# Output projection pieces behind the next step's scores in TensorE's order

## The chip, the cores and the metric

The kernel runs on one core of one Trainium2 chip. The metric is the device time of one execution in microseconds (us), the median of several runs. PE is TensorE, DVE VectorE, ACT ScalarE, POOL GpSimd and SP SyncE. Each engine executes its own instructions in order and waits for the others by semaphores.

## The reference

One transformer block on 512 tokens of width 1024. The first half is a mixer with 16 heads of three kinds (A: four differential heads with two score maps each; B: six heads over blocks of keys, which with this length see every earlier key; C: six sliding-window heads), an output projection, a gate and the residual. The second half is an expert layer with product keys, and a last normalisation.

```python
h = rmsnorm(x, norm1_g[l]) * (1.0 + sc1) + sh1
x = x + g1 * mixer(h, w_in[l], w_out[l], lam, lam_init, subln_g[l], sinks[l])
h = rmsnorm(x, norm2_g[l]) * (1.0 + sc2) + sh2
x = x + g2 * peer_ffn(h, peer_wq[l], peer_keys[l], peer_u[l], peer_v[l])
...
# end of the mixer
o = jnp.concatenate([oa.reshape(B, S, A_V_W), ob.reshape(B, S, B_W), oc.reshape(B, S, C_Q_W)], axis=-1)
return jnp.einsum('bse,ed->bsd', o, w_out)
```

## The kernel before

The tokens lie in four tiles of 128 (0 to 3). Attention is cut into 64 jobs, each one head for one query tile, in groups: kind C for tiles 0 to 3, kind A for tiles 0 to 3, then kind B for tiles 0 to 3 (jobs 40 to 63, six a tile). B is the last kind that a tile's output needs, so `TILE_END` is 45, 51, 57 and 63.

Every engine has its own loop over steps J, written out by hand; nothing plans the order at run time. TensorE's begins at L864. Step J issues, in this order:

- the scores of job J + 2 (`scores`, L727), which go to banks S0 and S1. For kinds B and C an even step issues the scores of two jobs and an odd step none. A scores matmul waits until DVE has read the bank's last contents (`soft_in`, L2055, with the distance penalty, recorded at L2067).
- in steps 0 to 39 a part of the input projection,
- the transposes of job J's probabilities (`transpose_probs`, L744, recorded at L753), which wait for ACT's exp (L1561); ACT copies them out (L1569),
- the product with the values of job J - 1 (`pv`, L756, recorded at L773),
- pieces of the output projection and the transposes that stand beside them, at the end of the step.

The output projection uses numbers split in a high and a low part: three matmuls of 512 columns for each 128 rows of `w_out` and each half of the output (`out_passes`, L790, recorded at L794, L795, L799). A token tile needs 48 matmuls, in pieces. Tile 0 has six: the rows of the C heads, nine matmuls for each half, in steps 41 and 43, and the rest in steps 49 to 52 (nine, six, nine, six). Tile 1 has four of twelve, in steps 55 to 58. Tile 2 has three, of 15, 15 and 18, in steps 61 to 63. Tile 3 is projected after the loop. A tile's rows are transposed one step before its first late piece (`o_columns_first` and `o_columns`, L830 and L784), ACT copies the high part to `oT` (L1576, L1582) and DVE makes the low part `oT_lo` (`o_low`, L2172). In these steps ACT also rounds the rows of `w_out` (`out_high`, L1603) and DVE subtracts to get their low part (`out_low`, L2166), from step 39 to 46.

What follows a tile's projection is on DVE: `add_mixer` for each half at 7 and 8 steps after the tile's end (L2132, L2135), `norm_in` and `norm_out` (L2141, then L2149 and L2152, which write the normalised rows `h2`), the square root between them on POOL (L1390). TensorE transposes these rows in two halves 10 and 11 steps after the tile's end (`h2_columns`, L841, recorded at L847): tile 0 in steps 55 and 56, tile 1 in steps 61 and 62. They wait for `h2`, and for their bank. ACT copies them to `h_hi` (L1610), and DVE's `h_low` (L2158) makes the low part and frees the bank. At the end of a step the pieces of the projection come first and `h2_columns` after them. In step 62 the early transposes of tile 3's rows (`o_columns_last`, L854) follow.

After the loop come the rest of tile 3's projection, the first projections to expert queries (L977 to L979), and the transposes of tile 3's normalised rows; from there DVE chooses the keys (L2257 onward) while TensorE computes the queries and then the expert layer.

Of the kernel before, what the change touches and what calls it, by code (L numbers as in the profile page):

```python
# [9 lines left out]
NT = S // P  # L10
# [56 lines left out]
TILE_END = [LAST[8 + i] for i in range(NT)]  # L67
# [107 lines left out]
def peer_block_kernel(nc, x, c_col, norm1_col, w_ada, b_ada, w_in, w_out, lam_vecs, subln_row, sinks_row,  # L175
# [4 lines left out]
    with ctx:  # L180
# [3 lines left out]
        def sem(name):  # L184
            return ctx.enter_context(nc.semaphore(name))
# [165 lines left out]
        s_wohi, s_wolo, s_othi = sem("w_out_hi_ready"), sem("w_out_lo_ready"), sem("o_hi_ready")  # L351
# [155 lines left out]
        def key_tiles(i, j):  # L507
            return range(max(0, i - 1), i + 1) if plan[j][0] == "C" else range(i + 1)

        def jobs_of(J):  # L510

            if plan[JOBS[J][1]][0] == "A":
                return [J]
            return [J, J + 1] if J % 2 == 0 else []
# [4 lines left out]
        C_TILES, AB_TILES = (5, 6, 7), ((4,), (0, 1, 2, 3))  # L519
# [57 lines left out]
        def _(pe):  # L577
            def take(b, key):

                if fillings[b]:  # L580
                    pe.wait_ge(free[b], fillings[b])
                fillings[b] += 1
                turn[key] = (b, fillings[b])
                return bank[b]

            def emptied(key):

                b, n = turn[key]
                pe.wait_ge(free[b], n)
# [3 lines left out]
            def take_side(key):  # L593

                b = side["next"]
                side["next"] = "G" if b == "S2" else "S2"
                side["open"] = b
                return take(b, key)
# [128 lines left out]
            def scores(J):  # L727

                maps = []
                for a in jobs_of(J):  # L730
                    i, j = JOBS[a]
                    for m, at in enumerate(plan[j][1]):
                        n = FIRST_MAP[a] + m
                        take(f"S{n % 2}", ("s", n))
                        maps.append((n, at, i, key_tiles(i, j)))
                    for n in NEEDS.get(a, ()):
                        emptied(("qk", n))
                for n, (qt, kk, part, rows), i, kt in maps:
                    b = f"S{n % 2}"
                    pe.matmul(bank[b][:, 0:len(kt) * P], qkT[part:part + rows, qt, i * P:i * P + P],  # L740
                              qkT[part:part + rows, kk, kt[0] * P:(kt[-1] + 1) * P],
                              start=True, stop=True).then_inc(full[b], 1)

            def transpose_probs(J):  # L744
                i, j = JOBS[J]
                b = f"T{J % 2}"
                ps = take(b, ("pT", J))
                if plan[j][0] == "A":
                    pe.wait_ge(s_comb, sum(plan[JOBS[a][1]][0] == "A" for a in range(J + 1)))
                else:  # L750
                    pe.wait_ge(s_exp, FIRST_MAP[J] + 1)
                for n, kt in enumerate(key_tiles(i, j)):
                    mm = pe.transpose(ps[:, n * P:n * P + P], Sb[:, FIRST_MAP[J] % 6, n * P:n * P + P], ident[:, :])  # L753
                mm.then_inc(full[b], 1)
# [32 lines left out]
            def o_high_ready(key):  # L787
                pe.wait_ge(s_othi, O_KEYS.index(key) + 1)

            def out_passes(ps, half, tiles, hi_of, lo_of, start, stop, low_keys):  # L790

                at = slice(half * 512, half * 512 + 512)
                for n, k in enumerate(tiles):
                    pe.matmul(ps[:, :], hi_of(k), out_hi(k, half), start=(start and n == 0), stop=False)  # L794
                    pe.matmul(ps[:, :], hi_of(k), wo_lo[k][:, at], start=False, stop=False)  # L795
                for key in low_keys:
                    emptied(key)
                for k in tiles:
                    mm = pe.matmul(ps[:, :], lo_of(k), out_hi(k, half), start=False, stop=(stop and k == tiles[-1]))  # L799
                return mm  # L800
# [7 lines left out]
            def out_proj(i, first, last):  # L808

                for half in range(2):  # L810
                    tiles = range(max(first - half * KD, 0), min(last - half * KD, KD))
                    if not tiles:
                        continue
                    low_keys = [("oT", i, 0), ("oT", i, 1)] if half == 0 and tiles[0] == 0 else []
                    for key in low_keys:
                        o_high_ready(key)
                    if tiles[0] == 0:
                        take_side(("y", i, half))
                    b = turn[("y", i, half)][0]
                    mm = out_passes(bank[b], half, tiles, o_high_of, o_low_of, tiles[0] == 0, tiles[-1] == KD - 1,  # L820
                                    low_keys)
                    if tiles[-1] == KD - 1:
                        mm.then_inc(full[b], 1)
# [9 lines left out]
            def out_proj_first(half, tiles, low_keys, first=False, last=False):  # L833
                if first:
                    take_side(("y", 0, half))
                b = turn[("y", 0, half)][0]
                mm = out_passes(bank[b], half, tiles, o_high_of, o_low_of, first, last, low_keys)
                if last:
                    mm.then_inc(full[b], 1)
# [17 lines left out]
            def out_proj_last(half, tiles, low_keys, first=False, last=False):  # L857
# [3 lines left out]
                if last:  # L861
                    mm.then_inc(full[b], 1)

            for J in range(-2, N + 1):  # L864
                if J + 2 < N:
                    scores(J + 2)
                if 0 <= J < len(PARTS):
                    for n, part in PARTS[J]:
                        if n in V_PLACE:
                            project_v(n, part)  # L870
                        else:
                            project(n, part)
                if 0 <= J < N:
                    transpose_probs(J)
                if 1 <= J <= N:
                    pv(J - 1)
                if J % 5 == 0 and 5 <= J <= 30:
                    mod_row(5 + J // 5, f"O{(GROUP_OF[J - 1] + 1) % 2}")

                since = J - TILE_END[0]  # L880
                if since == -6:
                    o_columns_first(C_TILES)
                if since == -4:
                    o_high_ready(("oT_first", C_TILES[0]))
                    pe.wait_ge(s_wolo, 3)
                    out_proj_first(0, C_TILES, [("oT_first", C_TILES[0])], first=True)
                if since == -2:
                    out_proj_first(1, C_TILES, [], first=True)
                if since == 3:
                    emptied(("o", 2 * NT))  # L890

                    for tiles, b in zip(AB_TILES, (f"T{(J + 1) % 2}", "O0")):
                        o_columns_first(tiles, b)
                if since == 4:
                    pe.wait_ge(s_wolo, 8)
                    for tiles in AB_TILES:
                        o_high_ready(("oT_first", tiles[0]))
                if 4 <= since < 8:
                    out_proj_first((since - 4) // 2, ((0, 1, 2), (3, 4))[since % 2],
                                   [("oT_first", tiles[0]) for tiles in AB_TILES] if since == 4 else [],  # L900
                                   last=(since % 2 == 1))
                for i in reversed(range(1, NT - 1)):
                    since = J - TILE_END[i]
                    if since == 3:
                        o_columns(i)
                    if 4 <= since < 8 and i < NT - 2:
                        out_proj(i, 4 * since - 16, 4 * since - 12)
                    if 4 <= since <= 6 and i == NT - 2:
                        out_proj(i, (0, 5, 10)[since - 4], (5, 10, 16)[since - 4])

                for i in reversed(range(NT - 2)):
                    if 10 <= J - TILE_END[i] < 12:
                        h2_columns(i, J - TILE_END[i] - 10, f"O{(2 * NT + i + 1) % 2}")
                if J == N - 2:
                    for b, tiles in EARLY_O:
                        o_columns_last(b, tiles)
# [135 lines left out]
            for phase, blocks in enumerate(PHASES):  # L1052
# [9 lines left out]
                for tb in blocks:  # L1062
                    for b in range(GB // 4):
# [9 lines left out]
                        i = BESIDE[tb] + b // 4  # L1073
# [1630 lines left out]
```

## Time and profile before

| | |
|---|---|
| median of 3 runs | 1521.2 us (1520.54 to 1522.17) |
| profiled execution, its own time | 1523.7 us |
| its span | 1521.9 us |
| mean granted TensorE clock over the span | 0.996 of full speed |
| PE busy | 98% of the span |
| DVE busy | 83% |
| ACT busy | 47% |

The span is the time from the first to the last instruction of the profiled execution; its own time is measured as for the other runs. Matmuls overlap their neighbours, so the duration of one is longer than what it adds: a matmul of 512 columns is recorded with 0.39 us and its neighbours start 0.23 us apart. Idle time stands in brackets behind an instruction, with what ended it. The granted clock of a window is a mean, 1.00 being the upper level of 2.4 GHz and 0.50 the lower of 1.2 GHz. The last steps of the attention lie between 212 us (step 40) and 286 us (step 64).

### The profile page before, as it was taken

The numbers are of one execution on the slowest core, as the hardware profiler recorded it, in microseconds if no ns is written. First come the engines' busy times: TensorE is split into PE (matmuls) and PEld (weight loads), VectorE is DVE, ScalarE is ACT, GpSimd is POOL, SyncE is SP. The second block draws the span as 40 slices with busy tenths as digits, with TensorE's granted clock in tenths as the row PEclk, the third lists the DMA queues.
The fourth block names the chain that finished last, engine by engine and source line by source line (L and its number), as shares of the span: only waits on it lengthen the run. The fifth ranks groups of instructions, "written<-read, shape, count | busy, mean of one in ns | idle before, by whom it ended". The sixth has DMA issues, their size and how long they took to land.

```text
span 1521.9 us, 24327 instructions
## 1 busy us (share of the span) xinstructions
PE 1485.8 (98%) x8276; PEld 1325.0 (87%) x8276; DVE 1270.7 (83%) x2491; ACT 713.5 (47%) x1411; POOL 621.2 (41%) x511
## 2 busy tenths in 40 slices
PE   5999999999999999999999999999999999999998
PEld 4887777888999999999989999999999988888886
DVE  6788665689999989898678888888999988888876
ACT  4444553233345747576554344444444444443344
POOL 1121300033461424253356555556767655555301
PEclk9999999999999999999999999999999999999999
DMA  9854320122355879899999999999999999999962
GB/s 360 296 175 155 144 79 1 40 100 90 106 186 181 281 230 297 276 300 301 318 362 378 354 359 355 364 339 369 396 385 389 369 371 411 383 380 391 346 243 104
DMA packets 164147, 417.14 MB, mean 274 GB/s; under 512 B 12745, under 2 KB 70217, under 8 KB 163921
## 3 DMA queue, kind: packets, MB, share of 16 engines
q1 hardware_dynamic: 95984, 244.88, 45.1%
q0 software_dynamic: 41472, 151.01, 26.3%
q10 hardware_dynamic: 26594, 20.05, 4.1%
q8 instruction: 49, 0.80, 0.2%
q14 instruction: 48, 0.39, 0.1%
HBM read 376.57 MB, written 38.80 MB: 273 GB/s over the span
## 4 chain that ended last, share of the span: by engine, by line
PE 79%; DVE 13%; DMA 3%; issue 1%; SPq 1%; ACT 1%; POOL 0%; ACTq 0%; DVEq 0%; POOLq 0%
PE bank_S L1092 17%; PE bank_O L1030 14%; PE bank_T L1092 11%; PE bank_S L1030 9%; PE bank_G L1092 6%; PE bank_T L1070 5%; PE bank_O L773 2%; DMA u_raw<-in_u_t 2%; PE bank_S L740 2%; DVE mod_acc L2294 2%; DVE mod_acc L2264 2%; DVE v_sb L2270 1%; DVE v_sb L2257 1%; DVE si L2276 1%; DVE si L2263 1%
## 5 line engine op out<-in xcount | busy, mean ns | idle before, releaser
L1725 ACT ACTIVATE v_hi<-v_raw 128x1024 fp32r<-128x1024 f32 x124 | 131.5, 1061 | 284.6 <-PE bank_G L1092 272.2
L1694 ACT ACTIVATE u_hi<-u_raw 128x1024 fp32r<-128x1024 f32 x128 | 135.4, 1058 | 207.8 <-PE bank_O L1030 104.9
L2575 DVE TENSOR_TENSOR v_lo<-v_raw,v_hi 128x1024 fp32r<-128x1024 f32 x124 | 152.1, 1227 | 86.6 <-ACT v_hi L1725 63.4
L1430 POOL DMA_INDIRECT row<-in_peer_v,stage x128 | 176.4, 1378 | 42.2 <-issue 38.1
L1030 PE MATMUL bank_S<-h_hi,u_hi 128*128 128x352 f32 x576 | 191.7, 335 | 1.4 <-ACT a_act L1745 1.3
L1430 POOL DMA_INDIRECT row<-in_peer_u,stage x128 | 145.4, 1136 | 103.9 <-POOL stage L1426 98.2
L1030 PE MATMUL bank_S<-h_lo,u_hi 128*128 128x352 f32 x576 | 184.9, 323 | 0.0
L2565 DVE SCALAR_TENSOR_TENSOR y<-row,wgt,y 128x1024 f32<-128x1024 f32 x128 | 164.2, 1283 | 0.0
L2591 DVE SCALAR_TENSOR_TENSOR row<-row,h 128x1024 f32<-128x1024 f32 x128 | 156.2, 1221 | 0.0
L1030 PE MATMUL bank_O<-h_lo,u_hi 128*128 128x352 f32 x448 | 144.7, 325 | 0.0
L1030 PE MATMUL bank_O<-h_hi,u_hi 128*128 128x352 f32 x448 | 143.8, 322 | 0.0
L1426 POOL COPY stage<-eidx 128x1 uint32<-128x1 uint32 (+1 forms) x128 | 78.3, 612 | 149.6 <-DVE y L2565 126.5
L1092 PE MATMUL bank_S<-v_hi,w_hi 128*128 128x512 f32 x372 | 125.1, 390 | 1.4 <-DVE w_lo L2555 1.4
L1092 PE MATMUL bank_S<-v_hi,w_lo 128*128 128x512 f32 x372 | 124.7, 389 | 0.0
L1092 PE MATMUL bank_S<-v_lo,w_hi 128*128 128x512 f32 x372 | 124.7, 389 | 0.0
L1030 PEld LDWEIGHTS bank_S<-h_hi,u_hi 128*128 128x128 f32 x576 | 108.7, 189 | 2.5 <-ACT a_act L1745 2.3
L1030 PEld LDWEIGHTS bank_S<-h_lo,u_hi 128*128 128x128 f32 x576 | 109.0, 189 | 0.0
L1413 POOL TENSOR_TENSOR u_lo<-u_raw,u_hi 128x1024 fp32r<-128x1024 f32 x23 | 55.1, 2396 | 126.1 <-ACT u_hi L1694 126.1
L1070 PE MATMUL bank_T<-hot_i,ones_of 128*128 128x128 f32 x768 | 101.5, 275 | 1.2 <-DVE hot_i L2474 0.8
L1070 PEld LDWEIGHTS bank_T<-hot_i,ones_of 128*128 128x128 f32 x768 | 97.6, 191 | 2.5 <-issue 1.3
L2465 DVE TENSOR_TENSOR ones_of<-bank_S,numbers 128x768 f32<-128x768 f32 x96 | 91.4, 953 | 8.8 <-PE bank_T L1070 6.7
L1092 PE MATMUL bank_T<-v_hi,w_hi 128*128 128x512 f32 x248 | 96.6, 389 | 0.0
(450 smaller groups left out, 3773.1 us busy)
## 6 DMA issues: line engine op xcount, KB each, us to landing
u_raw<-in_u_t SPq DMA_DIRECT2D x128, 512.0 KB
v_raw<-in_peer_v SPq DMA_DIRECT2D x128, 512.0 KB
g_in<-gates SPq DMA_DIRECT2D x32, 768.0 KB
ada_late<-in_w_ada SPq DMA_DIRECT2D x8, 2048.0 KB, 8.4
gates<-g_out SPq DMA_DIRECT2D x8, 2048.0 KB, 10.1
spill<-a_act ACTq DMA_DIRECT2D x64, 176.0 KB
a_act<-spill SPq DMA_DIRECT2D x16, 704.0 KB
w_raw<-in_w_in SPq DMA_DIRECT2D x20, 512.0 KB, 4.0
```

Of the source, the lines that this page charges most:

```text
L1030: mm = pe.matmul(ps[:, 0:DX], u, h[:, k, GT * P:S - XT], start=(n == 0), stop=(n == 3 * KD - 1))
L1070: mm = pe.matmul(ps[:, tok * P:tok * P + P], ones_of[B % 3][:, tok, :], hot_i[B % 3][:, tok, :], start=True, stop=True)
L1092: mm = pe.matmul(y_bank[t][half][:, :], w[pair][:, q, tt], v[:, q, half * 512:half * 512 + 512], start=(first and n == 0), stop=False)
L1413: pool.tensor_tensor(u_lo[c % 2], by_k(u_raw[:, c % 2, :]), by_k(u_hi[c % 2][:, :]).bitcast(f32), ALU.subtract).then_inc(s_ulo, 1)
L1426: pool.tensor_copy(stage[:, place:place + 1], eidx[:, bass.ds(n, 1)]).then_inc(s_stg, 1)
L1430: pool.indirect_dma_start(rows[slot][:, :], None, table[:, :], bass.IndirectOffsetOnAxis(stage[:, place:place + 1], 0))\
L1694: act.activation(u_hi[c % 2][:, :], u_raw[:, c % 2, :], ACT.Copy).then_inc(s_uhi, 1)
L1725: act.activation(v_hi_end[:, i % TAIL, :] if end else v_hi[:, c % 2, :], v_raw[c % 4][:, :], ACT.Copy)\
L2465: dve.tensor_tensor(ones_of[B % 3][:, :, :], iota_p.unsqueeze(1).to_broadcast([P, 4 + ON_SCALAR, P]), known.unsqueeze(2).to_broadcast([P, ...
L2565: dve.scalar_tensor_tensor(out=y0, in0=by_k(rows[2 * place + 1][:, :]), scalar=wgt[:, q], in1=y0, op0=ALU.mult, op1=ALU.add).then_inc(s_ac ...
L2575: dve.tensor_tensor(lo[:, q, :], v_raw[c % 4][:, :], hi[:, q, :].bitcast(f32), ALU.subtract)\
L2591: dve.scalar_tensor_tensor(out=rows[2 * place][:, :], in0=rows[2 * place][:, :], scalar=1.0, in1=h2[:, 0, :], op0=ALU.mult, op1=ALU.mult, ...
```

## The change

Every piece of the output projection of tiles 0, 1 and 2 leaves the end of its step J and is issued in step J + 1, directly behind the scores that this step issues, and in front of its input projection parts, its transposes and its product with the values. The waits that stood before the pieces move with them. The transposes at the end of a step (`o_columns_first`, `o_columns`, `h2_columns`, `o_columns_last`) stay where they were. Other engines' programs are unchanged.

```diff
@@ -861,9 +861,34 @@
+            def projections(since, i):
+
+                if i == 0:
+                    if since == -4:
+                        o_high_ready(("oT_first", C_TILES[0]))
+                        pe.wait_ge(s_wolo, 3)
+                        out_proj_first(0, C_TILES, [("oT_first", C_TILES[0])], first=True)
+                    if since == -2:
+                        out_proj_first(1, C_TILES, [], first=True)
+                    if since == 4:
+                        pe.wait_ge(s_wolo, 8)
+                        for tiles in AB_TILES:
+                            o_high_ready(("oT_first", tiles[0]))
+                    if 4 <= since < 8:
+                        out_proj_first((since - 4) // 2, ((0, 1, 2), (3, 4))[since % 2],
+                                       [("oT_first", tiles[0]) for tiles in AB_TILES] if since == 4 else [],
+                                       last=(since % 2 == 1))
+                elif i < NT - 2:
+                    if 4 <= since < 8:
+                        out_proj(i, 4 * since - 16, 4 * since - 12)
+                elif 4 <= since <= 6:
+                    out_proj(i, (0, 5, 10)[since - 4], (5, 10, 16)[since - 4])
+
             for J in range(-2, N + 1):
                 if J + 2 < N:
                     scores(J + 2)
+                for i in reversed(range(NT - 1)):
+                    projections(J - 1 - TILE_END[i], i)
                 if 0 <= J < len(PARTS):
...
@@ -880,33 +905,15 @@
                 if since == -6:
                     o_columns_first(C_TILES)
-                if since == -4:
-                    o_high_ready(("oT_first", C_TILES[0]))
-                    pe.wait_ge(s_wolo, 3)
-                    out_proj_first(0, C_TILES, [("oT_first", C_TILES[0])], first=True)
-                if since == -2:
-                    out_proj_first(1, C_TILES, [], first=True)
...
-                if since == 4:
-                    pe.wait_ge(s_wolo, 8)
-                    for tiles in AB_TILES:
-                        o_high_ready(("oT_first", tiles[0]))
-                if 4 <= since < 8:
-                    out_proj_first((since - 4) // 2, ((0, 1, 2), (3, 4))[since % 2],
-                                   [("oT_first", tiles[0]) for tiles in AB_TILES] if since == 4 else [],
-                                   last=(since % 2 == 1))
                 for i in reversed(range(1, NT - 1)):
                     since = J - TILE_END[i]
                     if since == 3:
                         o_columns(i)
-                    if 4 <= since < 8 and i < NT - 2:
-                        out_proj(i, 4 * since - 16, 4 * since - 12)
-                    if 4 <= since <= 6 and i == NT - 2:
-                        out_proj(i, (0, 5, 10)[since - 4], (5, 10, 16)[since - 4])
```

## Rows read from the trace of the kernel before

**Rows 1.** The profile's page: PE's busy time, and the chain that ended last by engine.

```profile
PE 1485.8 (98%) x8276; PEld 1325.0 (87%) x8276; DVE 1270.7 (83%) x2491; ACT 713.5 (47%) x1411; POOL 621.2 (41%) x511
...
PE 79%; DVE 13%; DMA 3%; issue 1%; SPq 1%; ACT 1%; POOL 0%; ACTq 0%; DVEq 0%; POOLq 0%
```

**Rows 2.** Windows: busy us (instructions) of PE, PEld, DVE, ACT, POOL; PEclk; DMA share, GB/s.

```profile
212.00:222.00 10.00, 9.84 (x57) 6.92 (x55) 7.27 (x22) 7.36 (x21) 2.95 (x1) 1.00 0.26 100
222.00:226.00 4.00, 2.41 (x18) 1.57 (x16) 3.93 (x9) 3.40 (x10) 0.00 (x0) 1.00 0.00 0
226.00:230.00 4.00, 4.00 (x19) 3.04 (x20) 2.58 (x8) 1.90 (x8) 0.00 (x0) 0.57 0.01 4
230.00:246.00 16.00, 16.00 (x97) 12.18 (x96) 8.93 (x23) 6.97 (x21) 0.55 (x1) 1.00 0.00 0
246.00:250.00 4.00, 3.42 (x17) 2.49 (x15) 3.96 (x7) 1.22 (x4) 0.00 (x0) 1.00 0.00 0
250.00:310.00 60.00, 60.00 (x353) 51.41 (x353) 37.25 (x62) 20.48 (x43) 4.92 (x4) 1.00 0.10 36
460.00:500.00 40.00, 37.38 (x237) 36.28 (x236) 38.45 (x61) 22.62 (x34) 9.02 (x7) 1.00 0.61 197
```

**Rows 3.** Timeline of PE, steps 41 to 48 (start us, us, work, idle before).

```profile
214.47 0.47 PE L794 MATMUL bank_G<-wo_hi,oT 128*128 128x512 f32 x1
...
216.72 0.49 PE L740 MATMUL bank_S<-qkT 64*128 64x128 f32 x4
...
223.18 0.41 PE L753 MATMUL bank_T<-ident,Sb 128*128 128x128 f32 x2 [0.40 <-ACT Sb L1561]
...
224.78 0.41 PE L753 MATMUL bank_T<-ident,Sb 128*128 128x128 f32 x2 [0.96 <-ACT Sb L1561]
...
225.96 1.09 PE L740 MATMUL bank_S<-qkT 64*128 64x256 f32 x4 [0.23 <-DVE low L2067]
```

**Rows 4.** Timeline of DVE, the scores of steps 44 and 46.

```profile
217.25 0.29 DVE L2067 CUSTOM_DVE_ANT_0 Sb<-bank_S,dist 128x128 f32<-128x128 f32 x1 [0.74 <-PE bank_S L740]
...
221.15 0.42 DVE L2067 CUSTOM_DVE_ANT_0 Sb<-bank_S,dist 128x256 f32<-128x256 f32 x1 [1.12 <-issue]
```

**Rows 5.** Timeline of ACT, from step 44's copy to step 47's exp.

```profile
221.32 0.28 ACT L1569 ACTIVATE pT<-bank_T 128x128 f32<-128x128 f32 x1 [0.72 <-PE bank_T L753]
...
224.04 0.50 ACT L1561 ACTIVATE Sb<-Sb,low 128x256 f32<-128x256 f32 x1
```

**Rows 6.** Timeline of PE, steps 55 and 56.

```profile
247.09 0.47 PE L794 MATMUL bank_G<-wo_hi,oT 128*128 128x512 f32 x1 [0.58 <-DVE oT_lo L2172]
...
250.04 0.66 PE L847 MATMUL bank_O<-ident,h 128*128 128x128 f32 x4
...
255.50 0.60 PE L847 MATMUL bank_O<-ident,h 128*128 128x128 f32 x4
```

**Rows 7.** Timeline of DVE, from group 9's output to tile 0's low half.

```profile
240.32 0.19 DVE L2110 RECIPROCAL rden<-den 128x6 f32<-128x6 f32 x1
...
248.76 1.23 DVE L2152 TENSOR_TENSOR h<-h,sh_row 128x1024 f32<-128x1024 f32 x1
...
254.03 0.69 DVE L2158 TENSOR_TENSOR h_lo<-bank_O,h_hi 128x512 fp32r<-128x512 f32 x1
```

**Rows 8.** The waits from 205 to 305 us (total us, times, longest).

```profile
PEld bank_O L847 <- DVE h L2152: 0.4, 1, 0.4
```

**Rows 9.** Timeline of PE, steps 61 and 62.

```profile
270.87 0.47 PE L794 MATMUL bank_G<-wo_hi,oT 128*128 128x512 f32 x1
...
274.38 0.60 PE L847 MATMUL bank_O<-ident,h 128*128 128x128 f32 x4
```

**Rows 10.** Timeline of DVE, the last operation on tile 1's rows.

```profile
272.55 1.23 DVE L2152 TENSOR_TENSOR h<-h,sh_row 128x1024 f32<-128x1024 f32 x1
```

**Rows 11.** Timeline of DVE, the last tile's second low half.

```profile
310.20 0.69 DVE L2158 TENSOR_TENSOR h_lo<-bank_T,h_hi 128x512 fp32r<-128x512 f32 x1 [0.29 <-ACT h_hi L1610]
```

**Rows 12.** Timeline of PE, the last tile's transposes.

```profile
307.39 1.04 PE L847 MATMUL bank_T<-ident,h 128*128 128x128 f32 x8
```
## The prediction

> **What bounds the kernel now.** I read the page first: PE is busy 98% of the span and the chain that ended last is 79% PE work [rows 1]. TensorE executes in order, so the change can gain only where PE is idle or its clock is down, and every new idle gap on PE is lost in full unless something later has slack. The windows over the attention steps in question show where that is [rows 2]: from 212 to 222 us PE is idle 0.16 us; from 222 to 226 it works 2.41 of 4 us; from 226 to 230 it is busy all the time, but at a mean granted clock of 0.57; then it is full and at clock 1.00 to 246; 0.58 us is missing from 246 to 250; from 250 to 310 nothing is missing. So the pool from which this change can draw is 1.59 us of idle time, the clock's fall (4 us at 0.57 instead of 1.00, so 4 x 0.43 = 1.7 us), and 0.58 us: 3.9 us in all, 0.26% of the span.
>
> **What moves.** There are 13 pieces: six of token tile 0 (steps 41, 43, 49 to 52), four of tile 1 (steps 55 to 58), three of tile 2 (steps 61 to 63). Each leaves the end of its step and stands in the next step, behind scores if that step issues any. Scores of these heads are issued in pairs in even steps, and the last pair goes out at step 61 or before, so only six pieces (of steps 41, 43, 49, 51, 55, 57) really change places with scores. No matmul is added or removed, and SP's and POOL's queues are untouched: the loads they issue wait for things that keep their order. But the end of a step holds something else: the transposes of the normalised rows of the tile two before, `h2_columns`, in steps 55, 56 (tile 0) and 61, 62 (tile 1), and in step 62 the early transposes of the last tile. These stay where they are, so the change puts them in front of the pieces of steps 55, 56, 61 and 62. That is the part I expect to decide.
>
> **Front, steps 42 to 48: little gain.** The scores of 44 and 46 now come 2.25 us (one piece of nine matmuls, 214.47 to 216.72) earlier [rows 3]. DVE takes them earlier: it sat idle before them (0.74 and 1.12 us [rows 4]). But two of the three idle gaps of PE, 0.40 and 0.96 us, are the transposes of steps 46 and 47 waiting for ACT's exps [rows 3]. ACT works in order: the copy of step 44's transposes at 221.32 after 0.72 us of idle, then w_out copy, exp, copy, w_out copy, exp, back to back to 224.04 [rows 5]. That train starts when PE delivers step 44's transposes, and they still stand behind both the scores and the piece: the order of those two does not move them. So both gaps stay. Only the third gap can go, 0.23 us before the scores at 225.96, which wait for DVE's read of the scores bank [rows 3] and DVE, which had 1.12 us to spare before step 46's scores, gets there earlier. With 0.1 us of small gaps before the piece at 214.47 I take a gain of 0.3 us (the 212 to 222 window misses 0.16 in all). Bounds: nothing, and all of 1.59 + 1.7 = 3.3 us if the gaps closed and the clock held. I stay near the lower end because the two exp waits are 1.36 of the 1.59 us.
>
> The pieces of steps 49 to 52 stand in a stretch without a gap; exchanging two blocks there costs and gives 0. Their waits for the weights' low parts and for the transposed rows can only be met more easily one block later.
>
> **Steps 55 and 56: a new wait.** Before, PE ends step 54's probabilities product at 247.09 - 0.58 = 246.51 us, waits 0.58 us for DVE, does the twelve matmuls of tile 1's first piece from 247.09 to 250.04 (2.95 us), then the transposes of tile 0's rows at 250.04 [rows 6]. The rows come from DVE, whose last operation on them runs from 248.76 for 1.23 us, to 249.99 [rows 7]: the weight load of the transposes had already waited 0.4 us for it [rows 8]. The piece was the cover, exactly long enough. Without it PE stands from 246.51 to 250.04, 3.53 us in place of 0.58: +2.95 us, and it does the piece afterwards. Can DVE be earlier? It is busy without a pause from 240.32 (group 9's output, which PE's product releases) to 249.99 [rows 7], and its earlier scores lie before that, where it was idle. So no. The second half's transposes (step 56) need a bank that DVE frees at 254.03 + 0.69 = 254.72 [rows 7]; PE reached them at 255.50 [rows 6], with scores, products and a piece of twelve matmuls behind the first half's; after the change as many blocks, of the same sizes, lie between, so these stay covered, by 0.8 us.
>
> **Steps 61 and 62: the same again.** PE starts tile 2's first piece, 15 matmuls, at 270.87 and the transposes of tile 1's rows at 274.38 [rows 9]. DVE ends those rows at 272.55 + 1.23 = 273.78 [rows 10]; that chain hangs on tile 2's transposes and, before them, on the last piece of tile 1, which both keep their distance to it. Without the cover PE stands from 270.87 to 273.78: +2.9 us. The transposes of step 62 and the last tile's early ones find their data long ready: 0.
>
> **The clock.** It fell to its lower level, 1.2 of 2.4 GHz, at about 226 us, after four microseconds in which PE was idle 1.59 us in three gaps; it did not fall from 460 to 500 us, where 2.62 us are idle over forty [rows 2]. The new gaps, 3.5 and 2.9 us each in one piece, are larger and denser than the first, so I expect a fall after each. One fall costs up to 1.7 us [rows 2]; if it begins while PE still waits, that part is free. I take 1.7 and 1.3, between bounds 0 and 1.7 each. The Trainium skill ("TensorE: Matmul & The Clock Gate", section "Why this matters for your kernels") ties the return to the lower clock to a single long idle gap between bursts of matmuls; by it the longer of the two new gaps would bring a fall and the shorter one may not, and the sum would be 1.3 us less. The trace does not agree with that, as its clock fell after three gaps of at most 0.96 us.
>
> **Does it reach the end?** PE has no idle time from 250 to 310. From 310 DVE's selection of keys is the chain; it begins with the last tile's low half at 310.20 [rows 11], behind transposes that PE reaches at 307.39 by its own order [rows 12]. So a delay of PE moves DVE's chain as well, and nothing that is paced by time alone waits there. All of it passes.
>
> **Sum.** -0.3 + 2.95 + 2.9 + 1.7 + 1.3 = +8.55, taken as +8.6 us. The profiled execution's span is 1521.9 us, its own time 1523.7; the median of the runs is 1521.2, 2.5 us less than the profiled time, which is a property of the profiled execution and not of the stretch. I add the difference to the median: 1529.8 us, +0.56%. No measurement of this kernel tells less than about 0.2%, 3 us, from no change.
>
> **Rivals.**
> (a) The two waits, but the clock holds through them or falls once: for it, it held over the scattered gaps after 460 us; against it, the fall at 226. -0.3 + 5.85 + 0 to 1.7 = +5.6 to +7.3, 1526.8 to 1528.5 us. Chance 0.25.
> (b) The front closes as well: ACT's exps of 46 and 47 come over 1 us earlier and the clock does not fall at 226, while the two waits and their clock cost what I forecast: 5.85 + 3.0 - 3.3 = +5.55 us, 1526.8 us. For it: little idle time has to go before the clock holds. Against: the order of ACT's train. Chance 0.12.
> (c) No change: the rows for the transposes are ready when PE arrives, because DVE's chain before 249.99 shortens, and the front gives its 0.3: 1520.9 to 1522 us. It needs DVE 3.5 us earlier though it is busy without a pause for 9.7 us. Chance 0.05.
> (d) Faster: the front decides. Its gaps close and the clock holds, -3.3 us, and also the 0.58 us before tile 1's piece goes: 1521.2 - 3.9 = 1517.3 us. The point from which this decides is that the two waits together cost under 3.3 us; by [rows 6 to 10] they cost 5.85 before any clock. Chance 0.03.
> The forecast itself has 0.55.
>
> **How the numbers follow.** The forecast's own range is 1528.5 to 1531 (the clock's 3.0 give or take 0.4, the front's 0 to 0.3, and some 0.8 us for the measurement, whose runs lie 1.6 us apart). (a) and (b) reach down to 1526.8, less a microsecond for the measurement; I go to 1525.0, since both can come together in part. Above, one more stall (bank freed late in step 56, under 1 us) gives 1532.0. That leaves (c), (d) and tails outside. Slower by over 0.2%: forecast, (a), (b), 0.91; within: 0.06; faster: 0.03.
>
> **What would show it.** In the profile after: step 55's transposes of `h` on PE with some 3.5 us idle before them, released by DVE's last operation on `h`; those of step 61 with 2.9 us; the piece of twelve matmuls behind the scores of 58; a granted clock below 1 after each; the gaps before the transposes of 46 and 47 still there; PE full otherwise. I am wrong if PE shows no wait on `h`, if the clock at 226 us holds, or if PE's delay at 300 us is 5 us or more and the end shows less.

## The result and the profile after

The changed kernel took 1530.36 us (median of 6 runs, 1528.55 to 1532.06) against 1521.18 us before (6 runs, 1520.16 to 1522.17). The ratio is 1.0055 with a 95% interval from 1.0045 to 1.0065: slower by 8.4 us, 6.8 to 9.9. The forecast was 1529.8.

The profiled execution of the changed kernel took 1529.78 us, with a span of 1528.0. Lines behind L863 have other numbers there: 7 more for the engines' programs that follow TensorE's, so DVE's last operation on the normalised rows is L2159 in place of L2152, and ACT's exp L1568 in place of L1561. First the waits of the changed kernel from 205 to 315 us (engine, line, waited for: us in total, times, longest):

```profile
PEld bank_O L847 <- DVE h L2159: 6.7, 2, 3.7
...
PE bank_O L847 <- DVE h L2159: 6.3, 2, 3.5
...
PE bank_T L753 <- ACT Sb L1568: 1.4, 2, 1.0
```

Both waits for the normalised rows are there, 6.3 us together, where before there was 0.4 us on a weight load [rows 8]. The two waits for ACT's exps are as long as they were [rows 3]. Next the timeline of PE at both places:

```profile
244.07 0.83 PE L773 MATMUL bank_O<-v_sb,pT 128*128 128x128 f32 x6
...
248.43 0.66 PE L847 MATMUL bank_O<-ident,h 128*128 128x128 f32 x4 [3.52 <-DVE h L2159]
249.01 1.38 PE L740 MATMUL bank_S<-qkT 64*128 64x512 f32 x4
...
255.50 0.60 PE L847 MATMUL bank_O<-ident,h 128*128 128x128 f32 x4
...
272.74 1.06 PE L773 MATMUL bank_O<-v_sb,pT 128*128 128x128 f32 x8
276.62 0.73 PE L847 MATMUL bank_O<-ident,h 128*128 128x128 f32 x4 [2.83 <-DVE h L2159]
```

The product of job 54 (issued in step 55) is followed by 3.52 us of idle time where 0.58 stood [rows 6], and that of job 60 by 2.83 us where none stood [rows 9]. The second half's transposes, at 255.50, wait for nothing. The scores at 249.01 took 1.38 us; the same form takes 1.13 at full clock (at 259.80). DVE, for which PE waits, ends the rows at 247.15 + 1.23 us and has no idle time on the way there from group 9's output:

```profile
238.69 0.19 DVE L2117 RECIPROCAL rden<-den 128x6 f32<-128x6 f32 x1 [2.03 <-PE bank_O L773]
...
245.83 1.28 DVE L2156 SCALAR_TENSOR_TENSOR h<-x_sb,rstd,a_row 128x1024 f32<-128x1024 f32 x1
247.15 1.23 DVE L2159 TENSOR_TENSOR h<-h,sh_row 128x1024 f32<-128x1024 f32 x1
...
252.65 0.69 DVE L2165 TENSOR_TENSOR h_lo<-bank_O,h_hi 128x512 fp32r<-128x512 f32 x1
```

DVE now waits 2.03 us for PE's product ahead of group 9's output, where before it had no idle time [rows 7]. This slack lies in front of the wait for that product, so it did not bring the rows forward against PE's work. The bank for the second half's transposes is free at 252.65 + 0.69 = 253.34, 2.2 us before PE reaches them. The windows (busy us and instructions of PE, PEld, DVE, ACT, POOL; granted clock; DMA share, GB/s) show the clock:

```profile
226.00:230.00 4.00, 3.56 (x23) 2.42 (x23) 3.32 (x12) 2.58 (x9) 0.00 (x0) 1.00 0.00 0
...
246.00:250.00 4.00, 1.57 (x8) 0.72 (x8) 3.10 (x4) 0.88 (x2) 0.00 (x0) 0.97 0.00 0
250.00:254.00 4.00, 4.00 (x12) 2.96 (x11) 2.77 (x7) 0.31 (x2) 0.00 (x0) 0.60 0.00 0
...
277.00:281.00 4.00, 4.00 (x13) 3.17 (x12) 0.69 (x1) 1.30 (x3) 0.00 (x0) 0.57 0.01 4
```

Two falls behind the two waits; and none from 226 to 230, where the profile of before had its one [rows 2].

**A local measure.** Whole runs of this kernel spread by some microseconds, so beside the ratio I use one stretch of each trace: from the start of the last matmul of the input projection, in step 39, ahead of everything the change touches, to the start of the last tile's transposes of normalised rows, behind it. In the profile of before:

```profile
210.22 0.39 PE L693 MATMUL bank_G<-h_hi,w_in_lo 128*128 128x512 f32 x1
```

to 307.39 [rows 12], 97.2 us. In the changed kernel:

```profile
210.05 0.39 PE L693 MATMUL bank_G<-h_hi,w_in_lo 128*128 128x512 f32 x1
...
314.75 1.04 PE L847 MATMUL bank_T<-ident,h 128*128 128x128 f32 x8
```

104.7 us. That is 7.5 us more than the profile of before.

### The profile page after: what moved, and what is told of

Its sections match the earlier page's. It is cut to its first block, busy times and chain, and to the rows that moved or that the text cites. A ratio compares the mean times of both kernels' runs of the same rounds, so it can differ in the third digit from the quotient of the medians.

```text
span 1528.0 us, 24327 instructions
## 1 busy us (share of the span) xinstructions
PE 1486.7 (97%) x8276; PEld 1325.8 (87%) x8276; DVE 1271.5 (83%) x2491; ACT 713.8 (47%) x1411; POOL 621.5 (41%) x511
## 4 chain that ended last, share of the span: by engine, by line
PE 78%; DVE 15%; DMA 3%; issue 1%; ACT 1%; SPq 1%; POOL 1%; ACTq 0%; DVEq 0%; POOLq 0%
PE bank_S L1099 17%; PE bank_O L1037 14%; PE bank_T L1099 11%; PE bank_S L1037 8%; PE bank_G L1099 6%; PE bank_T L1077 5%; PE bank_O L773 2%; PE bank_S L740 2%; DVE mod_acc L2301 2%; DVE mod_acc L2271 2%; DVE v_sb L2277 1%; DVE v_sb L2264 1%; DMA u_raw<-in_u_t 1%; DVE si L2283 1%; DVE si L2270 1%
## 5 line engine op out<-in xcount | busy, mean ns | idle before, releaser
L1077 PE MATMUL bank_T<-hot_i,ones_of 128*128 128x128 f32 x768 | 101.5, 275 | 0.8 <-ACT hot_i L1805 0.8
L1099 PE MATMUL bank_T<-v_lo,w_hi 128*128 128x512 f32 x248 | 96.5, 389 | 0.0
```

What stands on the lines that cost most here:

```text
L1077: mm = pe.matmul(ps[:, tok * P:tok * P + P], ones_of[B % 3][:, tok, :], hot_i[B % 3][:, tok, :], start=True, stop=True)
L1099: mm = pe.matmul(y_bank[t][half][:, :], w[pair][:, q, tt], v[:, q, half * 512:half * 512 + 512], start=(first and n == 0), stop=False)
```

## The experiments

Seven further kernels ran, one of them twice, and the kernel before was profiled twice more. The diffs are against the changed kernel. "Stretch" is the measure above, from one profile each; the ratio is to the kernel before on the same chip, with its 95% interval. Lines behind the edit have other numbers in each kernel, so go by the names: L2165 is `h_low` in one and the last operation on `h` in another.

| kernel | stretch, us | clock falls in it | ratio |
|---|---|---|---|
| before, first profile | 97.2 | 1 (at 226) | 1 |
| before, second profile | 96.3 | 0 | |
| before, third profile | 96.2 | 0 | |
| the change | 104.7 | 2 | 1.0055 [1.0045, 1.0065] |
| tile 0's pieces moved alone | 95.7 | 0 | 1.0001 [0.9992, 1.0010] |
| tile 1's alone | 100.6 | 1 | 1.0036 [1.0024, 1.0048] |
| tile 2's alone | 100.9 | 1 | 1.0027 [1.0016, 1.0038] |
| transposes of h ahead, pieces not behind scores | 107.3 | 2 | 1.0072 [1.0058, 1.0085] |
| the change with filled waits | 101.5 | 0 | 1.0038 [1.0023, 1.0053] |
| the change with the transposes of h behind the pieces | 94.9 | 0 | 0.9988 [0.9979, 0.9997] |
| the same again | 94.9 | 0 | 0.9993 [0.9984, 1.0002] |
| and the piece of step 43 behind the transposes | 94.0 | 0 | 0.9981 [0.9972, 0.9990] |

**Tile 0's pieces alone.** The seven pieces of tiles 1 and 2 are issued where they were:

```diff
                 for i in reversed(range(NT - 1)):
-                    projections(J - 1 - TILE_END[i], i)
+                    since = J - 1 - TILE_END[i]
+                    if i == 0:
+                        projections(since, i)
...
+                for i in reversed(range(NT - 1)):
+                    since = J - TILE_END[i]
+                    if not (i == 0):
+                        projections(since, i)
```

> Only the six pieces of token tile 0 go behind the next step's scores; the seven pieces of tiles 1 and 2 stay at the end of their steps, so they still cover the transposes of the normalised rows. Theory (the waits for those rows cost, and nothing else does): no wait of PE on h, and the front gain alone, 0.3 us where the clock still falls at about 226 us and 1.6 to 2 us where it holds as in the profile of the change: 1519.2 to 1521.0. Rival (putting pieces behind scores costs by itself, because everything behind a piece comes later): slower than before by at least 2 us.

Measured: a ratio of 1.0001, no wait on h, a stretch 0.5 us under the two profiles of before that have no fall of the clock. The median, 1521.27 us, lies 0.3 above the range expected, beside 1521.96 for before on that chip. Tile 0's pieces cost nothing behind scores; the rival falls for them.

**The transposes of h ahead of the pieces, and nothing else.** The pieces stay in their step, but behind `h2_columns` and `o_columns_last`:

```diff
-                for i in reversed(range(NT - 1)):
-                    projections(J - 1 - TILE_END[i], i)
...
                 if J == N - 2:
                     for b, tiles in EARLY_O:
                         o_columns_last(b, tiles)
+                for i in reversed(range(NT - 1)):
+                    projections(J - TILE_END[i], i)
```

> No piece is moved behind scores. Instead, inside the steps 55, 56, 61 and 62, the transposes of the normalised rows (and the last tile's early ones) are issued before the piece of the same step. Theory: both waits appear, 3.5 us in place of 0.6 and 2.8 us in place of 0, so +5.8 us, and one fall of the clock after each, +1.7 each, beside the old fall at 226 us which stays: +9.2 us, about 1530.4. Rival (the scores' place decides): within 1 us of before, 1520.5 to 1522.

Measured: 1.0072, +11.1 us of stretch over these two profiles of before. The order against these transposes is enough to make the kernel slower, with no score moved. It came out 1.9 us dearer than I expected, and the waits on L847 name what I had missed:

```profile
PE bank_O L847 <- DVE h L2159: 6.4, 2, 3.5
...
PE bank_O L847 <- DVE h_lo L2165: 2.0, 1, 2.0
```

The second half's transposes wait 2.0 us for their bank, which DVE frees with `h_low`. DVE reads the scores of jobs 58 and 59 before that, and here those scores stand behind the delayed piece; in the changed kernel they stand in front of it. DVE in this kernel:

```profile
253.90 0.69 DVE L2074 CUSTOM_DVE_ANT_0 Sb<-bank_S,dist 128x512 f32<-128x512 f32 x1 [5.47 <-PE bank_S L740]
...
256.04 0.69 DVE L2165 TENSOR_TENSOR h_lo<-bank_O,h_hi 128x512 fp32r<-128x512 f32 x1
```

DVE was idle 5.47 us before it got them, where in the changed kernel it was idle 1.34. So there the new place of the scores saves about 2 us that the order of the transposes alone would cost. The old fall at 226 us, which I expected to stay, was missing.

**Tiles 1 and 2, each alone.** The condition above with `i == 1` and with `i == 2`.

> Only the four pieces of tile 1 go behind the next step's scores; tile 0's and tile 2's stay. Theory: the first wait alone, about 3.5 us on h in step 55 in place of 0.6, with a fall of the clock behind it, and none in step 61 where tile 2's piece covers: 2.9 + 1.7 = +4.6 us, about 1526. Rival (the two waits are one delay that is passed on, so that one alone costs as much as both): 1530.

> Only the three pieces of tile 2 go to the next step, where no scores are left to issue: in their case nothing changes but the place against the transposes of h. Theory: the second wait alone, 2.8 us in step 61, with or without a fall of the clock: +2.8 to +4.5 us, 1524 to 1526. Rival (only the first wait matters): within 1 us of before.

The waits of tile 1's kernel, from 205 to 315 us:

```profile
PE bank_O L847 <- DVE h L2165: 3.5, 1, 3.5
```

and of tile 2's:

```profile
PE bank_O L847 <- DVE h L2165: 2.8, 1, 2.8
```

One wait each, of the lengths of the changed kernel, and one fall of the clock each. Against 96.2 us the stretches are +4.4 and +4.7 us (0.2 above the range expected for tile 2), and tile 0's is -0.5; they add up to +8.6, and the change has 104.7 - 96.2 = +8.5. So the costs add up, and both rivals fall: one wait alone does not cost as much as both, and the second matters too.

**The waits filled with matmuls.** Work that nothing uses keeps PE busy while it would wait:

```diff
                     if 10 <= J - TILE_END[i] < 12:
+                        if J - TILE_END[i] == 10:
+                            b = side["next"]
+                            pe.wait_ge(free[b], fillings[b])
+                            for _ in range((13, 11)[i]):
+                                pe.matmul(bank[b][:, :], out_hi(0, 0)[:, 0:P], wo_lo[0][:, 0:512], start=True, stop=True)
                         h2_columns(i, J - TILE_END[i] - 10, f"O{(2 * NT + i + 1) % 2}")
```

> The change, with 13 and 11 matmuls of 512 columns on weights already loaded, into a bank that the next piece overwrites, issued ahead of the two waits; they compute nothing that is used. They fill about 3.0 of 3.5 us and 2.5 of 2.8 us of the idle time. Theory (idle time and the clock that falls after it are two separate costs): both falls of the clock are gone, the ends of the waits stay where they are, so 3.4 us less than the change, about 1527. Rival (the falls cost nothing on the path): the same as the change, 1530.4, or later by what the fillers overrun.

The timeline of PE at the first wait, and the windows behind both:

```profile
244.45 3.24 PE L924 MATMUL bank_G<-wo_lo,wo_hi 128*128 128x512 f32 x13 [0.47 <-DVE oT_lo L2184]
247.53 0.63 PE L847 MATMUL bank_O<-ident,h 128*128 128x128 f32 x4
```

```profile
250.00:256.00 6.00, 6.00 (x35) 5.11 (x34) 2.80 (x8) 1.79 (x4) 0.00 (x0) 1.00 0.00 0
...
276.00:282.00 6.00, 6.00 (x39) 5.29 (x38) 1.22 (x4) 2.70 (x7) 0.00 (x0) 1.00 0.00 0
```

Both falls are gone and the stretch is 101.5: 3.2 us less than the change (3.4 expected), the price of two falls. What is left, 101.5 - 96.2 = 5.3 us, is the two waits without the clock (2.94 + 2.83 = 5.8) less tile 0's 0.5.

**The kernel before, profiled twice more.** No edit.

> The kernel before, unchanged, looked at again: is the fall of the clock at 226 us there each time? In the profile of the transposes ahead of the pieces it was missing although the scores stood where they stand before. Theory (the fall hangs on chance where the idle time is near what brings it, and the change did not remove it): missing in this look or the next; without it the stretch from the last matmul of the input projection to the last tile's transposes is about 95.5 us in place of 97.2. Rival (the scores' place holds the clock): a fall in both looks, 97.2 us in both.

> A second look at the kernel before, with the same expectations: by the theory the fall at 226 us comes and goes between looks, by the rival it is there in both.

The windows of the second profile, and its waits behind 225 us:

```profile
222.00:226.00 4.00, 2.41 (x17) 1.65 (x18) 3.93 (x9) 3.41 (x11) 0.00 (x0) 1.00 0.00 0
226.00:230.00 4.00, 3.45 (x24) 2.60 (x25) 3.38 (x10) 3.02 (x11) 0.00 (x0) 1.00 0.00 0
```

```profile
225.87 0.70 PE L740 MATMUL bank_S<-qkT 64*128 64x256 f32 x4 [0.22 <-DVE low L2067]
...
227.61 0.33 PE L830 MATMUL bank_T<-ident,o_tile 128*128 128x128 f32 x1 [0.22 <-DVE o_tile L2112]
...
228.70 0.44 PE L753 MATMUL bank_T<-ident,Sb 128*128 128x128 f32 x2 [0.33 <-DVE oT_lo L2172]
```

PE is busy 2.41 of the 4 us, exactly as in [rows 2], and the clock stays at 1.00. The third profile is the same. The stretch is 96.3 and 96.2: the fall had cost 1.0 us, not 1.7. Without it PE runs into two waits that the slow clock had hidden, 0.22 and 0.33 us (3.45 busy of 4 us from 226 to 230, where it was busy all the time).

**The transposes of h behind the pieces.** They move along:

```diff
                 for i in reversed(range(NT - 1)):
                     projections(J - 1 - TILE_END[i], i)
+                for i in reversed(range(NT - 2)):
+                    if 10 <= J - 1 - TILE_END[i] < 12:
+                        h2_columns(i, J - 1 - TILE_END[i] - 10, f"O{(2 * NT + i + 1) % 2}")
...
-                for i in reversed(range(NT - 2)):
-                    if 10 <= J - TILE_END[i] < 12:
-                        h2_columns(i, J - TILE_END[i] - 10, f"O{(2 * NT + i + 1) % 2}")
```

> The change, but the transposes of the normalised rows move with the pieces: they too leave the end of their step and are issued in the next step behind scores and piece, so the piece covers them again. Theory: the two waits on h are gone, no fall of the clock after 240 us, the front gain of 0.3 to 2 us stays: 1519.2 to 1521.0. Rival (pieces behind scores cost by themselves): at least 3 us slower than before.

> The kernel with the transposes of h behind the pieces once more, beside the next kernel on the same chip. Theory: the stretch to the last tile's transposes is 94.9 us again, 1.4 us under the two looks at before (96.2), so about 0.999 of before, 1520 to 1521. Rival (the gain was the spread of the runs): within 0.3 us of 96.2 in the trace.

PE at the start of step 56 (scores, the piece, then the transposes), at the time at which the changed kernel stands idle:

```profile
244.79 1.13 PE L740 MATMUL bank_S<-qkT 64*128 64x512 f32 x4
245.85 0.50 PE L794 MATMUL bank_G<-wo_hi,oT 128*128 128x512 f32 x1
...
248.71 0.60 PE L847 MATMUL bank_O<-ident,h 128*128 128x128 f32 x4
```

No wait, no fall, and the 0.58 us before this piece are gone too, because the scores of jobs 58 and 59 now stand between its inputs and it. The stretch is 94.9 both times, 1.4 us under 96.2. In the runs the gain shows once (0.9988, interval below 1) and once not (0.9993, its interval reaches 1.0002); 1.4 us is 0.09%.

**The piece of step 43 behind step 44's transposes and product**, on top of that:

```diff
                 for i in reversed(range(NT - 1)):
-                    projections(J - 1 - TILE_END[i], i)
+                    if (i, J - 1 - TILE_END[i]) != (0, -2):
+                        projections(J - 1 - TILE_END[i], i)
...
                 if 1 <= J <= N:
                     pv(J - 1)
+                if J - 1 - TILE_END[0] == -2:
+                    projections(-2, 0)
```

> As the kernel with the transposes of h behind the pieces, but tile 0's second piece (of step 43, issued in step 44) stands behind step 44's transposes and values product in place of in front of them. Theory of the front (the gaps before the transposes of steps 46 and 47 stay because ACT's train of w_out copies and exps starts from step 44's transposes, which stood behind the piece): the train starts 0.8 us earlier, the gaps of 0.40 and 0.97 us shrink to at most 0.5 us together, and the stretch is 94.0 us in place of 94.9. Rival (ACT is bound by something before it, or DVE's exponents come too late): gaps and stretch unchanged within 0.2 us.

PE and, below it, ACT at the front:

```profile
218.90 0.30 PE L753 MATMUL bank_T<-ident,Sb 128*128 128x128 f32 x1 [0.30 <-ACT Sb L1571]
...
222.44 0.44 PE L753 MATMUL bank_T<-ident,Sb 128*128 128x128 f32 x2
...
223.59 0.41 PE L753 MATMUL bank_T<-ident,Sb 128*128 128x128 f32 x2 [0.49 <-ACT Sb L1571]
```

```profile
220.15 0.27 ACT L1579 ACTIVATE pT<-bank_T 128x128 f32<-128x128 f32 x1
...
222.85 0.51 ACT L1571 ACTIVATE Sb<-Sb,low 128x256 f32<-128x256 f32 x1
```

The copy of step 44's transposes starts at once in place of after 0.72 us of idle time [rows 5], the gap at step 46 is gone and that at step 47 is 0.49 us; one of 0.30 us appeared at step 44. The stretch is 94.0 us, 0.85 less. This version is the fastest here: 0.9981 of before, 1519.56 us against 1522.16 on the same chip. Its interval overlaps those of the version that it builds on, so between these two only the trace decides.

## Why the prediction was right, and where its steps were not

- **The two waits** were the decisive step and came out as worked: 3.52 us in place of 0.58 (+2.94, forecast +2.95) and 2.83 us in place of none (forecast +2.9). The pieces of tile 1 alone bring about the first, those of tile 2 the second, and the order against the transposes alone both; with that order undone they are gone.
- **The second half's transposes** stayed covered, as forecast, but by 2.2 us and not 0.8: the scores, in front of the delayed piece, let DVE reach `h_low` earlier. That the cover hung on the scores was not in the forecast; the kernel with the piece in front of them has the wait of 2.0 us.
- **The clock behind the waits**: forecast 1.7 and 1.3, measured 3.2 together by the filled kernel. Their split was not as forecast: by the kernels with one wait each, the first fall cost 4.42 - 2.96 = 1.5 us and the second 4.66 - 2.82 = 1.8, an estimate from one profile each (the stretch above 96.2 us, less the wait). Nor did a part of either fall under the wait: the granted clock was 1.00 up to 249 us, with PE at work again from 248.43, and 1.00 up to 277 us, with PE at work from 276.62. The Trainium skill ("TensorE: Matmul & The Clock Gate", "Why this matters for your kernels") would have the longer gap bring a fall and the shorter perhaps not; in the changed kernel both brought one, so rival (a) is out.
- **The front** gave 0.5 us, by tile 0's pieces alone, against 0.3 forecast. The wait of 0.22 us before the scores went, as forecast, and so did that of 0.22 us at L830, which the first profile of before did not show. The gaps of 0.40 and 0.97 us before the transposes of steps 46 and 47 stayed for the reason given, ACT's train behind step 44's transposes: where those were put ahead of the piece, the gaps shrank.
- **The fall at 226 us was the step that failed.** I read it as a property of the kernel ("after four microseconds in which PE was idle 1.59 us"), left it in place on both sides and priced a fall by it at 1.7 us. It comes and goes between executions of the same program, in one of three profiles of before. The first two gaps stand in eleven of the profiles here, six of them with the third gap as well, and the clock fell in one, the profile of before that I worked from. There it cost 1.0 us. What decides it stays open. The forecast named a clock that holds at 226 us as a sign of being wrong, and in the changed kernel it held. The error did not show in the sum, because the forecast kept the fall on both sides, and it was absent from two of the three profiles of before as well: that is luck. It also accounts for 1.0 of the 2.5 us between profile and median, which I had put down to the profiled execution and not to the stretch. Rival (b) had the clock hold at 226 because the front closes; it held with the front open.
- **It reaches the end.** The stretch grew by 8.5 us over a profile of before without the fall, the median grew by 9.2, and the ratio gives 8.4.

Forecast +8.6; by the parts -0.5 + 2.94 + 2.83 + 3.2 = +8.5. The front and the clock were each 0.2 us off, in opposite directions. That the median came within 0.6 us of the forecast is closer than six runs that spread over 3.5 us can tell.

## What to carry to other kernels

When a block is moved, list what stood behind it on its engine as well as what stood in front: a block of matmuls can be the cover for a wait that does not show in the profile. Compare the end of the work that the instructions behind the block need with the end of the block. Here the first wait gave a sign, 0.4 us on the weight load; the second, covered with 0.6 us to spare (273.78 against 274.38), gave none. Move the waiting instructions along with their cover and the same change gains 1.4 us in place of losing 8.5. For effects of a few microseconds, compare one stretch between two fixed instructions: the three profiles of before gave 97.2, 96.3 and 96.2, the first with a fall of the clock, while their spans ran from 1519.4 to 1522.0.

## What the runs showed of the hardware

- Behind the same gaps of 0.40 and 0.97 us, and a smaller one, TensorE's clock fell in one of eleven profiles. Of six gaps of 2.8 to 3.6 us five were followed by a fall; the one that was not, in the kernel with the transposes ahead, had 2.83 us, the length that brought a fall in the changed kernel. In that same kernel a gap of 1.96 us was followed by one; there the clock had come back from the fall before it at about 251 us, and the gap began at 254.92. The windows of that kernel, behind its gap of 1.96 and behind its gap of 2.83 us:

```profile
257.00:262.00 5.00, 5.00 (x19) 4.01 (x19) 0.69 (x1) 1.30 (x3) 0.00 (x0) 0.66 0.00 0
...
280.00:284.00 4.00, 4.00 (x22) 3.32 (x21) 0.69 (x1) 1.30 (x3) 0.00 (x0) 1.00 0.02 4
```

- What lies behind the stretch is the same program in all these kernels, and took 1213.0 us in the second profile of before and 1215.8 in the third, with the same clock from 310 us to 1515. PE's waits for DVE and ACT from 400 us to the end are 4.9 us in the one and 7.5 in the other, so they hold 2.6 of the 2.8 us. Why DVE and ACT were later in one execution is open.
